# Last combination of a transformer kernel: diagonals on VectorE, mean and variance on ScalarE, two row tiles in flight

### What does this kernel compute?

```python
y = yb[dest].reshape(T, TOP_K, D)
y = jnp.einsum('tk,tkd->td', weights, y)          # TOP_K = 2
x = layer_norm(ALPHA * x + gf * y, ln2_g[l], ln2_b[l])

def layer_norm(x, g, b):
    mu = jnp.mean(x, axis=-1, keepdims=True)
    var = jnp.mean(jnp.square(x - mu), axis=-1, keepdims=True)
    return (x - mu) * lax.rsqrt(var + LN_EPS) * g + b
```

### What does the change do?

VectorE makes the sixteen diagonals, ahead of everything else it does in the stage. For each tile ScalarE makes three passes: a copy scaled by -1/1024 whose accumulated output is the negative mean, an addition of it (the centred tile), and a square whose accumulated output is the variance. VectorE no longer takes statistics; it gates and adds the residual, and later scales by rstd and the norm's scale, and adds the bias. Residuals of tiles 0 and 1 come first, then the norm of tile t is followed by the residual of tile t + 2. The tile buffer has three slots, and the centred tile has three of its own.

```diff
--- before.py
+++ after.py
@@ -2162,27 +2162,33 @@
         bc = sb("bc", [P, 3, D])
         dg = sb("dg", [P, nt, TOPK, P])
         ps = [cx.enter_context(nc.psum_tensor(f"cb_ps{b}_{layer}", [P, D], F32)) for b in range(2)]
-        u = sb("u", [P, 2, D])
+        u = sb("u", [P, 3, D])
+        c = sb("c", [P, 3, D])
+        junk = sb("junk", [P, D])
         z = sb("z", [P, 2, D])
         x2 = sb("x2", [P, 2, D])
-        stats = sb("stats", [P, 2, 2, 6])
-        mv = sb("mv", [P, 2, 2])
+        mean = sb("mean", [P, 2])
+        var = sb("var", [P, 2])
         veps = sb("veps", [P, 1])
         rstd = sb("rstd", [P, 2])
         filler = sb("filler", [P, 1])
         y_loaded, x_loaded = [sem(f"y_loaded{t}") for t in range(nt)], [sem(f"x_loaded{t}") for t in range(nt)]
         gate_loaded, norm_loaded, out_stored = sem("gate_loaded"), sem("norm_loaded"), [sem(f"out_stored{b}") for b in range(2)]
-        weights_spread, summed, gated, added, stats_done = sem("weights_spread"), sem("summed"), sem("gated"), sem("added"), sem("stats_done")
-        mv_ready, eps_done, rstd_done = sem("mv_ready"), sem("eps_done"), sem("rstd_done")
+        weights_spread, summed, gated, added, mean_done = sem("weights_spread"), sem("summed"), sem("gated"), sem("added"), sem("mean_done")
+        scaled, var_ready, eps_done, rstd_done = sem("scaled"), sem("var_ready"), sem("eps_done"), sem("rstd_done")
         centered, x2_ready = sem("centered"), sem("x2_ready")
         block = cx.enter_context(nc.Block())
 
         @block.gpsimd
         def _(pool):
             def spread(t):
-                pool.wait_ge(mv_ready, t + 1)
-                nc.gpsimd.tensor_tensor(veps[:, :], mv[:, t % 2, 1:2], C["eps"][:, 15:16], ALU.add).then_inc(eps_done, 1)
+                pool.wait_ge(var_ready, t + 1)
+                if t >= 1:
+                    pool.wait_ge(rstd_done, t)
+                nc.gpsimd.tensor_tensor(veps[:, :], var[:, t % 2:t % 2 + 1], C["eps"][:, 15:16], ALU.add).then_inc(eps_done, 1)
                 pool.wait_ge(eps_done, t + 1)
+                if t >= 2:
+                    pool.wait_ge(scaled, t - 1)
                 nc.gpsimd.tensor_tensor(rstd[:, t % 2:t % 2 + 1], veps[:, :], C["mhalf"][:, 0:1], ALU.pow).then_inc(rstd_done, 1)
             for t in range(nt):
                 spread(t)
@@ -2208,9 +2214,23 @@
             act.dma_start(bc[:, 2, :], A["ln2_b"][layer].partition_broadcast(P)).then_inc(norm_loaded, 16)
             for t in range(1, nt):
                 act.dma_start(x[:, t, :], xs[t0 + t]).then_inc(x_loaded[t], 16)
+
             for t in range(nt):
-                for k in range(TOPK):
-                    nc.scalar.activation(dg[:, t, k, :], C["ident"][:, :], ACT.Copy, scale=R["wt"][:, k, t:t + 1]).then_inc(weights_spread, 1)
+                at = t % 3
+                act.wait_ge(added, t + 1)
+                if t >= 1:
+                    act.wait_ge(var_ready, t)
+                if t >= 2:
+                    act.wait_ge(centered, t - 1)
+                nc.scalar.activation(junk[:, :], u[:, at, :], ACT.Copy, scale=-1.0 / D, accum_out=mean[:, t % 2:t % 2 + 1]).then_inc(mean_done, 1)
+                act.wait_ge(mean_done, t + 1)
+                if t >= 3:
+                    act.wait_ge(scaled, t - 2)
+                nc.scalar.activation(c[:, at, :], u[:, at, :], ACT.Identity, bias=mean[:, t % 2:t % 2 + 1]).then_inc(centered, 1)
+                act.wait_ge(centered, t + 1)
+                if t >= 2:
+                    act.wait_ge(eps_done, t - 1)
+                nc.scalar.activation(junk[:, :], c[:, at, :], ACT.Square, scale=D ** -0.5, accum_out=var[:, t % 2:t % 2 + 1]).then_inc(var_ready, 1)
 
         @block.tensor
         def _(pe):
@@ -2227,38 +2247,41 @@
 
         @block.vector
         def _(dve):
+            for t in range(nt):
+                for k in range(TOPK):
+                    nc.vector.tensor_scalar(dg[:, t, k, :], C["ident"][:, :], R["wt"][:, k, t:t + 1], None, ALU.mult).then_inc(weights_spread, 1)
             dve.wait_ge(gate_loaded, 16)
-            def stats_of(t):
-                w = u[:, t % 2, :]
+
+            def residual(t):
+                w = u[:, t % 3, :]
                 for n in range(2):
                     cols = slice(n * 512, (n + 1) * 512)
                     dve.wait_ge(summed, 2 * t + n + 1)
-                    nc.vector.tensor_tensor(u[:, t % 2, cols], ps[t % 2][:, cols], bc[:, 0, cols], ALU.mult).then_inc(gated, 1)
+                    if t >= 3:
+                        dve.wait_ge(centered, t - 2)
+                    nc.vector.tensor_tensor(u[:, t % 3, cols], ps[t % 2][:, cols], bc[:, 0, cols], ALU.mult).then_inc(gated, 1)
                 dve.wait_ge(gated, 2 * t + 2)
                 dve.wait_ge(x_loaded[t], 16)
                 nc.vector.scalar_tensor_tensor(w, x[:, t, :], ALPHA, w, ALU.mult, ALU.add).then_inc(added, 1)
-                dve.wait_ge(added, t + 1)
-                for n in range(2):
-                    nc.vector.bn_stats(stats[:, t % 2, n, :], u[:, t % 2, n * 512:(n + 1) * 512]).then_inc(stats_done, 1)
-                dve.wait_ge(stats_done, 2 * t + 2)
-                nc.vector.memset(filler[:, :], 0.0)
-                nc.vector.bn_aggr(mv[:, t % 2, :], stats[:, t % 2, :, :]).then_inc(mv_ready, 1)
 
             def norm(t):
-                dve.wait_ge(mv_ready, t + 1)
-                nc.vector.scalar_tensor_tensor(z[:, t % 2, :], u[:, t % 2, :], mv[:, t % 2, 0:1], bc[:, 1, :], ALU.subtract, ALU.mult).then_inc(centered, 1)
-                dve.wait_ge(centered, t + 1)
                 dve.wait_ge(rstd_done, t + 1)
                 if t >= 2:
+                    dve.wait_ge(x2_ready, t - 1)
+                dve.wait_ge(var_ready, t + 1)
+                nc.vector.scalar_tensor_tensor(z[:, t % 2, :], c[:, t % 3, :], rstd[:, t % 2:t % 2 + 1], bc[:, 1, :], ALU.mult, ALU.mult).then_inc(scaled, 1)
+                dve.wait_ge(scaled, t + 1)
+                if t >= 2:
                     dve.wait_ge(out_stored[t % 2], 16 * (t // 2))
-                nc.vector.scalar_tensor_tensor(x2[:, t % 2, :], z[:, t % 2, :], rstd[:, t % 2:t % 2 + 1], bc[:, 2, :], ALU.mult, ALU.add).then_inc(x2_ready, 1)
-
-            stats_of(0)
+                nc.vector.tensor_tensor(x2[:, t % 2, :], z[:, t % 2, :], bc[:, 2, :], ALU.add).then_inc(x2_ready, 1)
+
+            residual(0)
+            residual(1)
             dve.wait_ge(norm_loaded, 32)
             for t in range(nt):
                 norm(t)
-                if t + 1 < nt:
-                    stats_of(t + 1)
+                if t + 2 < nt:
+                    residual(t + 2)
```

### What does the profiler show before the change?

How to read it: one execution, slowest core, us unless ns; L and a number is a source line. 1 busy time by engine, 2 the same in 40 slices (tenths; PEclk the granted TensorE clock), 3 DMA queues, 4 the chain that set the end, 5 groups by cost and what they waited for, 6 DMA issues and landing times. The chain is left out here.

```text
span 3740.1 us, 44421 instructions
## 1 busy us (share of the span) xinstructions
PE 3333.6 (89%) x14480; PEld 2236.0 (60%) x14480; DVE 2712.6 (73%) x2845; ACT 1844.5 (49%) x2133; POOL 1459.5 (39%) x1129
## 2 busy tenths in 40 slices
PE   7999699999795999999959996999989599999994
PEld 3555355544484788888834453555437478888781
DVE  2444466677586899899966654777868688998896
ACT  1222233344311888888823322333332188888881
POOL 2111011121211877777731110111112287777772
PEclk9999799999896999999979997999999699999997
DMA  7655532111442997698754337221115278997974
GB/s 298 224 217 187 167 86 67 52 50 44 150 152 87 410 365 307 267 360 314 308 213 144 120 102 194 63 64 43 41 37 207 112 284 334 351 365 286 351 290 197
DMA packets 258764, 739.65 MB, mean 198 GB/s; under 512 B 55456, under 2 KB 149440, under 8 KB 205272
## 3 DMA queue, kind: packets, MB, share of 16 engines
q0 software_dynamic: 114288, 528.57, 36.8%
q1 hardware_dynamic: 129816, 157.73, 13.8%
q10 hardware_dynamic: 14544, 51.92, 3.7%
HBM read 723.62 MB, written 129.61 MB: 228 GB/s over the span
## 5 line engine op out<-in xcount | busy, mean ns | idle before, releaser
L2109 DVE TENSOR_TENSOR ex_wl<-ex_wr,ex_wh 128x2048 fp32r<-128x2048 f32 x440 | 988.1, 2288 | 62.8 <-ACT ex_wh L2054 62.6
L2054 ACT ACTIVATE ex_wh<-ex_wr 128x2048 fp32r<-128x2048 f32 x440 | 843.0, 1916 | 76.3 <-PE ex_yp L2017 54.0
L1250 ACT ACTIVATE at_pt<-at_st 128x1024 f32<-128x1024 f32 (+1 forms) x336 | 336.6, 1004 | 550.5 <-PE at_st L1185 549.0
L1296 DVE TENSOR_REDUCE at_nm<-at_sc 128x1 f32<-128x1280 f32 (+1 forms) x276 | 378.7, 1372 | 213.8 <-PE at_sc L1150 211.4
L809 PE MATMUL zp<-w_in,hT 128*128 128x480 f32 x960 | 424.5, 576 | 12.8 <-DMA w_in<-in_w_in 9.8
L1310 DVE TENSOR_TENSOR at_acc<-at_acc,at_pt 128x1024 f32<-128x1024 f32 x256 | 321.1, 1254 | 94.3 <-ACT at_pt L1250 92.1
L1936 POOL DMA_INDIRECT ex_wr<-in_w_down,piece_of x152 | 314.4, 2069 | 46.3 <-issue 46.3
L1199 PE MATMUL at_op<-at_pt,at_va 128*64 128x512 f32 (+1 forms) x1344 | 315.7, 599 | 0.2
L1185 PE MATMUL at_st<-at_q,at_km 96*128 96x512 f32 (+3 forms) x1008 | 267.5, 406 | 16.9 <-DMA at_q<-at_nmT 14.9
L809 PEld LDWEIGHTS zp<-w_in,hT 128*128 128x128 f32 x960 | 173.0, 194 | 160.7 <-issue 138.4
L1185 PEld LDWEIGHTS at_st<-at_q,at_km 96*128 96x128 f32 (+1 forms) x1008 | 181.3, 194 | 104.8 <-issue 52.0
(11 more groups left out here) (285 smaller groups left out, 5976.5 us busy)
## 6 DMA issues: line engine op xcount, KB each, us to landing
ad_w<-in_w_ada POOLq DMA_DIRECT2D x48, 1024.0 KB, 8.6
q_mla<-qT SPq DMA_DIRECT2D x40, 384.0 KB, 4.3
k_mla<-kT SPq DMA_DIRECT2D x40, 384.0 KB, 5.0
at_km<-k_mla SPq DMA_DIRECT2D x16, 960.0 KB, 12.1
at_q<-q_mla SPq DMA_DIRECT2D x32, 384.0 KB, 11.2
w_in<-in_w_in SPq DMA_DIRECT2D x6, 1920.0 KB, 26.2
q_gqa<-gqT SPq DMA_DIRECT2D x20, 512.0 KB, 6.6
cy<-y_s POOLq DMA_DIRECT2D x10, 1024.0 KB, 8.5
```

Source lines behind the costliest of these rows:

```text
L1250: nc.scalar.activation(pt[:, j % PT, :, 0:nq], st[:, j % 2, :, 0:nq], ACT.Exp).then_inc(exp_done, 1)
L1296: nc.vector.tensor_reduce(nm[:, v % 3, s:s + 1], score_bank(A_NO[v, s])[:, 0:kb * P], AX.X, ALU.max, negate=True).then_inc(max_done, 1)
L2054: nc.scalar.activation(wh[:, q], wr[:, u, p], ACT.Copy).then_inc(hi_done, 1)
L2109: nc.vector.tensor_tensor(wl[:, q], wr[:, u, p], wh[:, q].bitcast(F32), ALU.subtract).then_inc(lo_done, 1)
```

### How long did it take before?

| what | value |
|---|---|
| time, median of 3 runs | 3728.19 us |
| the 3 runs | 3726.89, 3728.19, 3740.9 us |
| span of the profiled execution | 3740.1 us |
| mean granted TensorE clock of the profiled execution | 0.945 |
| last stage, first load issued to end of span | 3662.16 to 3740.1 us |
| ScalarE issues the loads of the norm's scale and bias rows, and of the second residual tile | 3663.04, 3663.52, 3664.25 us |
| first activation's table load on ScalarE | 3671.40 us, 1.28 us |
| first matmul of the stage | 3673.54 us |
| first gating on VectorE | 3677.40 us |
| VectorE busy, 3686 to 3700 us | 12.70 of 14.00 us |
| ScalarE busy, 3686 to 3741 us | 0 |
| share of the DMA engines, 3662 to 3673, 3686 to 3700, 3700 to 3715 us | 0.91, 1.01, 0.20 |
| bytes moved, 3673 to 3686 us | 422 GB/s |

### What was expected?

VectorE was taken to bound the last stage's loop at about 7.14 us a tile. Savings of 7.3 us in the loop and 3.4 at its start, 10.8 together, took 3728.2 to 3717.4 us; predicted 3717, between 3709 and 3726.

### Did it help?

Change in run time: -0.42%.

Over 8 runs each, the kernel took 3735.97 us before (median, 3726.89 to 3740.9) and 3718.65 us after (3716.03 to 3724.88). The ratio is put at 0.9958, with a 95% interval of 0.9948 to 0.9967: faster by 0.42%, or 12.3 to 19.4 us of 3736. (The two medians alone differ by 17.3 us, a ratio of 0.9954.)

The account below looks back on a forecast made before the run.

Parts of the forecast that it names:

- The sign: Whole kernel: faster, by 10.8 us or 0.3%, with chance 0.86 of a result within 0.5%.
- The start of the loop: Last stage: tile 1's load lands near 3684 us, its residual ends near 3685.2 against 3688.64 before, saving 3.4 us.
- The early diagonals gain nothing beyond that: Start of the last stage: diagonals made earlier add nothing to the 3.4 us, since tile 1's load ends the wait.
- The loop: Last stage, tile 1's residual to last VectorE operation: four chains of 5.6, three stretches of 5.1, final 2.5; 40.2 against 47.6 us.
- the chain: A tile's statistics beside VectorE: about 3.75 us on ScalarE with handovers, then GpSimd's epsilon and power of 1.40; 5.6 us.
- the pace: Last stage's loop: two tiles in flight take about 10.7 us, 5.35 us a tile.
- VectorE's round: VectorE's work per tile in the loop: gating 1.28, residual 1.22, scaling 1.28, addition about 1.22; 5.1 us with gaps.
- ScalarE's terms: ScalarE per tile in the loop: three passes of 1.1 us or so and two accumulator reads of 0.19 us.
- the power's row: GpSimd's power per tile in the loop, taken from the profile before as 1.40 us.
- The rival of a slow ScalarE chain: Last stage's loop: 2 us a pass makes ScalarE's chain 8.4 us, whole time 3729 us; slower by over 0.5% had 0.04.

### Why the change gained a little more than forecast

**Main cause.** VectorE bounded the stage's loop with 7.14 us a tile, 6.65 of work and 0.49 of waiting. The change leaves it 4.91 us of work, and the tiles came 5.26 us apart on average. Moving the statistics and the centring to ScalarE is the larger share: with diagonals on VectorE and two tiles in flight, but the statistics still on VectorE, the last stage took 73.0 us, against 77.9 before and 65.1 after the full change. It pays only because two tiles are in flight. With one in flight and the statistics on ScalarE the stage took 91.3 us, as VectorE stood 4.46 us a tile for the statistics.

**The sign held, and the size was too small.** The forecast was a gain of 10.8 us, 0.3%, within half a per cent. Measured were 0.42%; the interval, 0.33% to 0.52%, reaches a little past the half per cent. 10.8 us lies under the interval's lower end of 12.3. The stage itself gained 12.9 us, 2.1 more than forecast; what the profiled spans show beyond that, 4.1 us, lies ahead of the stage, in code that the change leaves alone. The predicted 3717 us and the measured 3718.65 agree more closely than the gains do, and that is luck: the kernel before came out at 3735.97 us over 8 runs, where the first three had given the 3728.19 from which the gain was taken.

**The start of the loop: right.** The prediction let the loop start with the second residual tile, queued behind the norm's rows, and saw that tile land near 3684 us, 21.8 us into the stage. VectorE began its addition 22.0 us into the stage, after waiting 6.35 us for that load. The start gained 3.2 us, against 3.4 forecast.

**"The early diagonals gain nothing beyond that": nearly right.** With the diagonals back on ScalarE the first gating came 4.7 us later and the stage took only 0.6 us longer, because the load still ended VectorE's wait for the second residual. What remained was a wait of 0.79 us for the first tile's power.

**The loop: the mechanism right, the chain mis-sized.** The forecast gave the loop 40.2 us: four times the chain of statistics from a tile's residual to its norm, "5.6 us in all" with 1.40 us for GpSimd's power, and VectorE's own work between. It took 38.0 us, and saved 9.5 us instead of 7.3. The term that was off is the chain. Where the power was long (1.42 us), the norm began 5.34 to 5.36 us after the tile's residual, 0.44 of it idle on VectorE. Where it was short (0.54 us), the chain was done after 4.4 us. The sum went by every second tile, four in all, and the trace has one of them of the first kind. In two more VectorE was still busy when the power ended. There its work on the tile between, with a wait of 0.52 us for a store in one and of 0.44 us for the other tile's power in the other, set the 5.31 and 5.35 us from residual to norm. The last chain lay open at 4.46. So the pace, 5.35 us a tile in the forecast, was 5.26 up to the last norm but one, and most of the difference sits at the very end: from there to the last norm took 4.03 us (3712.75 to 3716.78), where the sum had 5.6. VectorE's round was 4.91 us rather than 5.1. ScalarE's terms were right: passes of 1.06, 1.15 and 1.06 us and two reads of 0.19, against 1.1 and 0.19.

**Why the power's row misled.** In the kernel before, all eight powers took 1.40 to 1.48 us, so 1.40 was read as the cost of the operation. By the runs after the change it was 0.54 us and a wait. In the kernel after, the three long ones (1.42 to 1.43 us) each began while VectorE added two tiles in SBUF, and ended about 0.40 us after that addition (3686.21 and 3686.62, for one; VectorE's norm, which waited for that power, began at 3686.66). The five short ones (0.54 to 0.57) began while VectorE was idle or gating, which reads one tile in PSUM and one in SBUF. With VectorE idle at every power, in the run with one tile in flight, all eight were short. The Trainium skill, page "SBUF — State Buffer", section "Who interferes with whom", has the rule: "A DVE instruction with two SBUF inputs contends with a GpSimd instruction that reads SBUF" (DVE is VectorE). The trace agrees with it in the power, 1.42 us against 0.54. In the kernel before, the power began inside the centring, which reads two tiles in SBUF, and ended 0.40 us after it too (centring to 3734.44, power to 3734.84):

```profile
3727.79 1.28 DVE L2254 SCALAR_TENSOR_TENSOR cb_x<-cb_z,cb_rstd,cb_bc 128x1024 f32<-128x1024 f32 x1 [0.49 <-POOL cb_rstd L2186]
...
3733.13 1.31 DVE L2249 SCALAR_TENSOR_TENSOR cb_z<-cb_u,cb_mv,cb_bc 128x1024 f32<-128x1024 f32 x1
3733.17 0.19 POOL L2184 TENSOR_TENSOR cb_veps<-cb_mv,c_eps 128x1 f32<-128x1 f32 x1 [5.48 <-DVE cb_mv L2245]
3733.44 1.40 POOL L2186 TENSOR_TENSOR cb_rstd<-cb_veps,c_mhalf 128x1 f32<-128x1 f32 x1
```

By this reading VectorE's wait of 0.49 us a tile was for a power that its own centring had held up; no run of the kernel before without that overlap was made. The epsilon additions there do not fit as they stand: seven of the eight, as the one at 3733.17, began 0.04 us after the centring did and took their short 0.19 us.

**The rival of a slow ScalarE chain** (2 us a pass, 3729 us) did not come: the passes took 1.06 to 1.15 us.

**What stays open.** With the loads of expert outputs held back until the second residual tile had landed, from the third or from the fourth tile on, the first norm began 3.3 and 4.1 us earlier, yet the stage took 69.1 and 68.4 us, since later tiles came late. The load bound the start; whether some order of the loads shortens the stage is not known. The Trainium skill, page "DMA: Bandwidth & Descriptors", section "Issuing engines are not separate DMA queues", states that transfers issued by different engines run on the same 16 DMA engines and interleave. The trace agrees: the second residual tile, on ScalarE's queue, had landed 15.5 and 17.3 us into the stage when SyncE held its own loads back, against 22.0 when it did not.

### What carries over to other kernels?

Before work is moved off the bounding engine, write down the chain that replaces it and the time after which the bounding engine needs its answer: here 4.5 to 5.4 us of chain against 4.9 us of other work, which two tiles in flight cover but for 0.44 us and one does not. Where a start is made earlier, look for the next thing that the loop's first round needs; here a queued load swallowed 4 of the 4.7 us of earlier diagonals. A small operation with a long duration in the trace may be waiting inside its row: compare its instances by what the other engines ran when each began.

### What was not expected of the hardware?

- GpSimd's power of 128x1 elements showed 0.54 us or 1.40 to 1.60 us, by whether VectorE was inside an operation on two SBUF tiles when it began. The addition of epsilon showed 0.19 us, or 0.96 to 1.13 where it began 0.16 to 0.31 us inside such an operation; where it began 0.04 us inside one, in the kernel before, it stayed at 0.19.
- The reverse was not seen. A power that began at 3690.11 us during a gating was still running when VectorE began its residual addition at 3690.43, and that addition took its usual 1.23 us.
